# Moving the sum-of-squares product to the end of its turn in the attention stage of a hybrid decoder layer

**Profiler page.** One profiled execution on the slowest core, in us unless ns is written; L12 is line 12 of the kernel. 1 busy time (PEld: TensorE's weight loads), 2 busy tenths in 40 slices (PEclk: granted clock), 3 DMA queues, 4 the chain that ended last, 5 costly groups with the idle time before them and its releaser, 6 DMA issues.

```text
span 1097.7 us, 14769 instructions
## 1 busy us (share of the span) xinstructions
PE 993.2 (90%) x5380; PEld 671.5 (61%) x5380; DVE 416.1 (38%) x934; ACT 328.9 (30%) x803; POOL 145.7 (13%) x284
## 2 busy tenths in 40 slices
PE   5999999999988999999998963999999999999940
PEld 3565446455645655555554663888887888878830
DVE  2132053656654655455554245311111111111147
ACT  2233107455544644343332110111111111111115
POOL 2010003011053000000000001101001010010055
PEclk9999999999999999999999965899999999999985
DMA  9508000002005001011111363499999999999367
GB/s 346 128 1 315 11 0 1 1 20 68 1 19 204 9 1 39 1 40 39 39 39 39 134 260 120 154 340 351 341 346 346 327 352 327 345 358 340 147 215 284
DMA packets 59185, 176.95 MB, mean 161 GB/s; under 512 B 14720, under 2 KB 18176, under 8 KB 50944
## 3 DMA queue, kind: packets, MB, share of 16 engines
q1 hardware_dynamic: 51936, 159.54, 39.6%
q0 software_dynamic: 7200, 16.79, 4.6%
HBM read 151.14 MB, written 33.55 MB: 168 GB/s over the span
## 4 chain that ended last, share of the span: by engine, by line
PE 74%; issue 14%; DVE 4%; ACT 3%; DMA 3%; POOL 2%; SPq 0%; POOLq 0%; DVEq 0%; ACTq 0%
PE ps L975 21%; PE ps L599 12%; PE ps L986 10%; PE ps L602 8%; PE ps L573 6%; PE ps L883 5%; PE ps L827 2%; PE ps L790 2%; PE ps L914 1%; PE ps L853 1%; DMA mem<-in_w_in 1%; POOL mem L2032 1%; DMA expert_rows<-mem 1%; PE ps L694 1%; PE ps L683 1%
## 5 line engine op out<-in xcount | busy, mean ns | idle before, releaser
L975 PEld LDWEIGHTS ps<-mem 128*128 128x128 f32 x2048 | 236.5, 194 | 16.1 <-issue 16.1
L975 PE MATMUL ps<-mem 128*128 128x128 f32 x2048 | 236.8, 277 | 0.9 <-DVE mem L1845 0.9
L573 PE MATMUL ps<-ident,mem 128*128 128x128 f32 (+1 forms) x848 | 123.9, 280 | 19.4 <-DVE mem L1397 7.8
L573 PEld LDWEIGHTS ps<-ident,mem 128*128 128x128 f32 (+1 forms) x848 | 100.8, 142 | 64.1 <-issue 48.4
L599 PE MATMUL ps<-mem 128*128 128x512 f32 (+2 forms) x384 | 132.1, 503 | 4.8 <-ACT mem L1034 2.5
L883 PE MATMUL ps<-mem 128*128 128x512 f32 x256 | 119.4, 602 | 4.0 <-ACT mem L1280 3.6
L986 PE MATMUL ps<-mem 128*128 128x512 f32 x256 | 115.7, 595 | 0.0
L599 PEld LDWEIGHTS ps<-mem 128*128 128x128 f32 x384 | 72.9, 192 | 58.7 <-issue 51.4
L1257 ACT ACTIVATE mem<-ps,nmx 128x512 f32<-128x512 f32 (+3 forms) x96 | 55.0, 576 | 132.4 <-DVE nmx L1650 70.8
L1850 DVE TENSOR_TENSOR mem<-mem,ps 128x256 f32<-128x256 f32 x32 | 13.5, 421 | 201.6 <-PE ps L975 201.6
L602 PE MATMUL ps<-mem 128*128 128x512 f32 x192 | 83.4, 592 | 0.0
(11 more groups left out here) (322 smaller groups left out, 1023.5 us busy)
## 6 DMA issues: line engine op xcount, KB each, us to landing
mem<-in_w_gate SPq DMA_DIRECT2D x32, 1024.0 KB, 6.6
mem<-in_w_up SPq DMA_DIRECT2D x32, 1024.0 KB, 8.7
mem<-in_w_down SPq DMA_DIRECT2D x32, 1024.0 KB, 10.5
expert_rows<-mem SPq DMA_DIRECT2D x64, 256.0 KB, 3.2
mem<-in_x SPq DMA_DIRECT2D x16, 512.0 KB, 5.3
expert_rows<-mem SPq DMA_DIRECT2D x16, 512.0 KB, 5.5
mem<-in_w_in SPq DMA_DIRECT2D x2, 2048.0 KB, 13.5
mem<-in_w_out SPq DMA_DIRECT2D x1, 4096.0 KB, 13.4
```

Source lines behind the costliest of these rows:

```text
L573: return pe.transpose(out, in_, IDENT[0:n, 0:n])
L975: ins = pe.matmul(ps[2 + 2 * u + g][:, m * P:(m + 1) * P], WGU[w][:, g, k, m * P:(m + 1) * P], XGT[u][:, k, :], start=(k == 0), stop=(k == ...
```

**Starting point.**

- time, median of 3 runs: 1100.45 us (1099.34 to 1101.19)
- profiled execution, its own time: 1099.53 us
- its span in the profile: 1097.7 us
- TensorE busy: 993.2 us, 90% of the span
- VectorE, ScalarE, GpSimd busy: 416.1, 328.9, 145.7 us
- chain that ended last, by engine: TensorE 74%, issue 14%, VectorE 4%, ScalarE 3%
- attention stage in the trace: about 343 to 609 us from the span's start

**Task.**

```python
def rmsnorm(x, g):
    y = xf * lax.rsqrt(jnp.mean(xf * xf, axis=-1, keepdims=True) + EPS)
    return (y * g).astype(x.dtype)

# mla: 8 query blocks of 128 rows, 8 heads, causal
    s = (q_nope . k_nope + q_rope . k_rope) * scale          # masked
    p = softmax(s)
    o = p @ v                                                # (S, 8 * 64)
...
y_a = rmsnorm(mla(...), mla_norm_g)                          # norm over the 512 columns of o
x = x + concatenate([y_m, y_r, y_a]) @ w_out
x = x + hier_moe(rmsnorm(x, norm2_g), ...)
```

**Modification.** On TensorE the call of `squares(t)` leaves `between(n)` and goes to the end of the body of turn n. In the turns with attention heads it now stands behind `probs_turn(n)` and the `values` part of the turn; for the last tile (turn 66) it stands behind `x2n_turn(1)` and `router(0)`. Neither its turn nor the instructions of any other engine change.

```diff
             def between(n):
                 for t, off in due(n):
-                    if off == plan(t)["squares"]:
-                        squares(t)
                     for b in range(2):
                         if off in plan(t)[f"half{b}"]:
                             parts = ((0, 1, 2), (3, 4, 5), (6, 7)) if t < NT - 1 else (tuple(range(KD)),)
@@
                     x2n_turn(n - N - 1)
                 if N + 2 <= n <= N + NT:
                     router(n - N - 2)
+                for t, off in due(n):
+                    if off == plan(t)["squares"]:
+                        squares(t)
             x2n_turn(NT - 1)
             router(NT - 1)
```

**Forecast.** TensorE was taken to bound the attention stage, with the output projection's need for ScalarE's 1/rms as next fence. Terms 1.1 + 0.9 - 0.3 = 1.7 us gave 1098.7 us, range 1096.7 to 1100.5.

**Effect.** The edit hardly moved the run time (-0.38%).

With the change the median is 1094.82 us (1092.24 to 1097.87, 17 runs) against 1099.61 us (1096.94 to 1101.39, 17 runs) for the kernel before in the same comparison. The ratio is 0.9962, 95% interval [0.9953, 0.9971]: faster by 0.38%, some 4.2 us (3.2 to 5.2). The profiled execution took 1093.62 us, its span is 1091.8 us (1097.7 before).

What follows compares the result with a forecast made beforehand.

Steps and rivals of the forecast that it cites:

- The 9.4 us of waits: TensorE's waits before the sum-of-squares product at seven of eight tiles; all vanish there, most reappearing at the output projection.
- Tile 0 wins 1.1 us: Tile 0's output projection, begun at 395.65 though L1280 ends at 394.41, can begin about 1.1 us earlier.
- Tiles 1 to 3 win nothing: At tiles 1 to 3 ScalarE works without a gap up to L1280, so the wait merely moves to the projection: 0.
- Tiles 4 to 6 win 0.9 us: ScalarE's evacuation there no longer waits for transposes behind the product: 0.18 us at tile 4, 0.44 at 6, together some 0.9.
- Tile 7 loses 0.3 us: Product behind a router product delays 1/rms, evacuation and next router product by 0.65 us, partly absorbed: a 0.3 us loss.
- Sum 1.7 us: Attention-stage gains and loss, 1.1 + 0.9 - 0.3 us, carried whole to the kernel's end, giving 1098.7 us.
- one possible event: Possible bonus at tile 6: with less idle time the slow stretch, six products in 4.47 us, may go, 1.7 us more.
- The slower case that was named: Idle time gathered ahead of the projection slows three more tiles: 3.5 us lost, 1103.9 us; slower overall had chance 0.08.

**Why the prediction was right on the waits and wrong on what follows them.**

**The main cause.** Some 4.2 us (3.2 to 5.2) were won. About 2.1 us of it are waits: TensorE reaches the output projections earlier because the transposes and the values product are done while GpSimd still adds the squares. This part is shown by traces, from the first scores product on: with the move at tiles 0 to 3 alone the projection came 0.98 us earlier at tile 3, with the move at tiles 4 to 6 alone 1.25 us earlier at tile 6, with all of them 2.25 us at tile 6, and tile 7 gave 0.2 back. The cause of the other half is not shown. By a fit over 88 runs (the kernel before, the changed one and three with the move at some tiles) about 1.4 us of it (0.3 to 2.4) goes with TensorE's granted clock, whose mean rose from 0.9586 to 0.9601, at 0.92 us for each 0.001; that mean also counts the end of the span, where TensorE has no products. In the traces the other half lies behind tile 7's projection.

**The 9.4 us of waits mostly do not leave the time**, as the next fence is the output projection. Right. 9.2 us of waiting vanished in front of the sum-of-squares product, and the wait in front of the projection grew from 3.6 to 7.8 us.

**Tile 0 wins 1.1 us.** Right: 1.08 us by the trace. It was read from the slack between the end of ScalarE's 1/rms and the begin of the projection.

**Tiles 1 to 3 win nothing.** Right: 1.08, 0.99, 1.00 and 1.00 us won up to tiles 0, 1, 2 and 3. ScalarE works through to its 1/rms there without a gap, and the product is long done.

**Tiles 4 to 6 win 0.9 us.** The mechanism was right, the term too small: 1.25 us (0.28, 0.42 and 0.55). It was read as ScalarE's idle time ahead of its evacuation, 0.18 and 0.44 us at tiles 4 and 6, and the trace has 0.31 at tile 5. That idle time counts from the end of the instruction before, but ScalarE begins an instruction some 0.1 us ahead of that end when nothing holds it: after the change the evacuation began at 534.50 us, behind a read of the accumulator that began at 534.41 and took 0.19 us. The wait cost its idle time and that overlap.

**Tile 7 loses 0.3 us.** Right in kind, 0.2 us: its new place behind a router product delays ScalarE's 1/rms, which now waits 1.36 us for it, and the evacuation behind that. The size is the difference between the change and a kernel with the old place at tile 7 alone, counted from tile 6's projection and without slow products.

**Sum 1.7 us, carried to the end, since what follows starts from the last router product.** This is the step that failed. Waits worth 2.05 us alone would still have lain in the range, but the work behind was taken to last as long as before, with the granted clock at zero in the sum but for one possible event, 1.7 us of slow products at tile 6. That event hardly changed (4.26 us for six products, before 4.47). In the two traces of before and after, the time from tile 7's projection to the end of the last router product fell by 1.9 us and that of the first expert products by 1.0 us, as fewer of them fell into a stretch at the lower clock, and the time behind TensorE's last product by 1.4 us. The other part of the miss was the start: the sum began at 1100.45 us, the median of three runs, and 17 runs of the same kernel have 1099.61, so 0.84 of the 3.9 us between forecast and time have nothing to do with the change.

That the clock is a term of its own is also seen in the attention. It fell behind waits of 1.3 to 1.8 us in some executions and not in others, at 1.4 to 1.7 us each: in eight traced executions at tile 0 once, at tile 3 twice and at tile 6 five times, and in two of them, one with the move at tiles 4 to 6 alone, nowhere. What falls is the granted clock, from its level of 2.4 GHz to 1.2: with the move at tiles 0 to 3 alone it was 0.99 from 504 to 508 us, when TensorE was busy for 2.54 of 4 us, and 0.58 in the 4 us behind. In these traces the falls in the attention do not give the change its gain: there is one in each of the three traces with the old order, and there are two, none, two and one in the four with a move and no unread products. The Trainium skill, page "TensorE: Matmul & The Clock Gate", section "What's actually happening", says that a monitor gates the clock by how busy the array has been recently, and that it runs free of the kernel's start, so that the point at which the clock changes differs from run to run. The traces agree in that the point differs: code that is the same up to tile 0 ran at a granted clock of 1.00 there in two executions of the kernel before and at 0.60, from 392 to 396 us, in the one with unread products at later tiles. In the changed kernel with two products that nobody reads ahead of each projection of tiles 3 to 6, inside the waits, no tile was slow, the stretch from the first scores product to tile 7's projection took 267.8 us instead of 269.5, and the time was 0.49% under before [0.9937, 0.9964]. It is one trace, and one with empty waits had no slow tile either.

**The slower case that was named**, three more tiles with slow products, 1103.9 us, did not come as a mean. It exists in part in single executions: with the wait gathered ahead of the projection the clock fell at tile 3 in two of the three traces where that tile's wait was gathered and left empty (4.51 us for six products instead of 2.81).

**What stays open.** Not shown is what shortens the time behind tile 7's projection. The stretch from there to the last router product took 33.3 to 33.9 us in the three traces with the old order throughout (two of the kernel before, one of it with unread products inside its waits), and 31.7 to 33.2 us in the five with a move at some tiles, 1.3 us less in the mean, though the order within that stretch is the old one in three of these five. In every one of the eight the granted clock falls to 0.50 near the last router products, between 638.5 and 644.5 us, and comes back only during the first expert products, between 685 and 691.5 us. Whether the earlier arrival decides how many products fall into that, or chance, no run here separates. The first expert products, up to the next group, took 10.1 to 11.1 us, and the time behind TensorE's last product 39.9 to 42.9 us. Both differ between traces of the same kernel too (11.1 and 10.1 us, 41.3 and 40.8 us in the two of the kernel before). The end was shortest, 39.9 us, in both traces with the move at all tiles, and 40.7 to 42.9 us in the other six; no run shows a reason for it.

**What to carry to other kernels.**

When a wait is filled by moving work, follow the moved engine to its next fence and ask which engine sets that one: the gain is the slack there (1.1 us at tile 0, nothing at tiles 1 to 3), not the wait that vanished. A gain in one stage is not simply carried to the end: where the granted clock may fall, give it a spread in the range, and take the starting time from more than three runs when some tenths of a per cent matter. Before such a difference is explained, cut the spans of several traces at fixed points. Here 359.8 us of the experts were equal within 0.03 us in all eight, and the differences lay in a few stretches outside them. Whether products that nobody reads are cheaper than a rest that can't be shortened is a thing to try; one trace suggests it.

**What the runs showed of the hardware.**

The granted clock fell behind waits of 1.27 to 1.82 us, when the products around them were short, and six 512-column products then took 4.26 to 4.51 us instead of 2.74 to 2.84; with the same wait of 1.65 us it did not fall in another execution. It stood at 0.50 from the last router products to the first expert products in all eight traces, and again while TensorE had no work at the end of the span. Time and mean granted clock go together closely: 0.92 us for 0.001. The runs of the changed kernel spread from 1092.2 to 1097.9 us; about the levels of the fit over 88 runs 0.8 us (root mean square) are left.
